# Two of eight ring slots of the weighted expert sums on TensorE

**Profiler page.** The page is one execution under the profiler, slowest core; times in us unless marked ns, Lnnn a source line. Parts: engine busy times, 40 slices in busy tenths (PEclk is TensorE's granted clock), DMA queues, the critical chain, the costliest instruction groups (busy, mean ns, idle before and its releaser), DMA issues.

```text
span 2334.4 us, 15010 instructions
## 1 busy us (share of the span) xinstructions
PE 809.4 (35%) x4865; PEld 529.4 (23%) x4865; DVE 1618.8 (69%) x1873; ACT 126.9 (5%) x246; POOL 1263.6 (54%) x713
## 2 busy tenths in 40 slices
PE   5799999976998991000000000010000000000000
PEld 0266677633664770000000000010000000000000
DVE  0302000110005789999999999999998999999998
ACT  1100001110002011000000000000000000000100
POOL 0000232460000437678767777878887677777764
PEclk7899999998999995555555555555555555555555
DMA  9956798996667879999999998999999999999996
GB/s 390 398 216 232 261 394 315 359 405 261 237 249 288 361 310 422 409 408 422 422 374 392 379 403 359 419 422 422 421 422 423 376 386 422 360 390 384 403 392 271
DMA packets 132271, 850.79 MB, mean 364 GB/s; under 512 B 16432, under 2 KB 20656, under 8 KB 37504
## 3 DMA queue, kind: packets, MB, share of 16 engines
q0 software_dynamic: 101520, 671.43, 70.6%
q1 hardware_dynamic: 30704, 178.81, 19.9%
HBM read 844.90 MB, written 5.28 MB: 364 GB/s over the span
## 4 chain that ended last, share of the span: by engine, by line
PE 27%; issue 23%; DVE 20%; POOL 18%; DMA 10%; DVEq 1%; ACT 1%; SPq 0%; POOLq 0%; ACTq 0%
PE PS L647 20%; POOL ring L324 18%; DVE ring L1340 7%; DMA ring<-peer_u,uidx 4%; DMA ring<-w_ada 3%; PE PS L573 2%; DVE mixT L1353 2%; DMA ring<-peer_v,uidx 1%; PE PS L673 1%; DMA ring<-cache_v,pg_i 1%; DVE uT L1353 1%; DVE uT L1284 1%; DVE mixT L1286 1%; DVE uT L1282 1%; DVE mixT L1234 1%
## 5 line engine op out<-in xcount | busy, mean ns | idle before, releaser
L324 POOL DMA_INDIRECT ring<-peer_u,uidx x288 | 561.2, 1949 | 430.4 <-DVE uidx L1292 242.7
L324 POOL DMA_INDIRECT ring<-peer_v,uidx x288 | 578.8, 2010 | 212.8 <-DVE uT L1353 123.4
L1340 DVE SCALAR_TENSOR_TENSOR ring<-ring,uT 128x2048 f32<-128x2048 f32 x288 | 646.8, 2290 | 40.1 <-DMA ring<-peer_u,uidx 36.3
L925 PE MATMUL PS<-cst,uT 128*128 128x128 f32 x32 | 7.2, 418 | 1172.8 <-DVEq L1407 1172.8
L647 PE MATMUL PS<-hT,ring 128*128 128x288 f32 x1536 | 381.7, 408 | 1.6 <-DMA ring<-w_pq 1.6
L1353 DVE SCALAR_TENSOR_TENSOR uT<-ring,uT 128x2048 f32<-128x2048 f32 x144 | 338.0, 2347 | 8.2 <-DVE uT L1401 1.3
L1353 DVE SCALAR_TENSOR_TENSOR mixT<-ring,uT,mixT 128x2048 f32<-128x2048 f32 x144 | 337.9, 2346 | 0.0
L647 PEld LDWEIGHTS PS<-hT,ring 128*128 128x128 f32 x1536 | 288.9, 190 | 100.9 <-issue 23.9
L925 PEld LDWEIGHTS PS<-cst,uT 128*128 128x128 f32 x32 | 6.5, 227 | 1173.2 <-DVEq L1407 1173.2
L324 POOL DMA_INDIRECT ring<-cache_k,pg_i x64 | 60.0, 937 | 144.3 <-PE PS L673 108.7
L647 PE MATMUL PS<-mixT,ring 128*128 128x288 f32 x512 | 128.4, 409 | 0.0
(11 more groups left out here) (232 smaller groups left out, 790.3 us busy)
## 6 DMA issues: line engine op xcount, KB each, us to landing
ring<-w_ada SPq DMA_DIRECT2D x96, 1024.0 KB, 8.9
ring<-w_in SPq DMA_DIRECT2D x32, 1024.0 KB, 5.4
ring<-w_out SPq DMA_DIRECT2D x16, 1024.0 KB, 5.0
ring<-w_pq SPq DMA_DIRECT2D x16, 1024.0 KB, 9.0
ring<-peer_u,uidx POOLq DMA_INDIRECT x288, 13.3
ring<-peer_v,uidx POOLq DMA_INDIRECT x288, 10.1
xT<-x_t SPq DMA_DIRECT2D x1, 2304.0 KB, 27.3
kv_out<-uT SPq DMA_DIRECT2D x1, 2304.0 KB, 11.1
```

What stands on the lines that cost most here:

```text
L324: pool.indirect_dma_start(out=ring[:, r, width * m:width * (m + 1)], out_offset=None, in_=table, in_offset=bass.IndirectOffsetOnAxis(ap=in ...
L1340: v.scalar_tensor_tensor(ring[:, r, :], ring[:, r, :], 1.0, h2n[:, t, :], ALU.mult, ALU.mult, accum_out=act[:, bass.ds(i * len(slots) + (c ...
```

**Timings so far.**

- median of 3 executions: 2336.74 us (2333.58 to 2338.74)
- the profiled execution: 2336.24 us, its span 2334.4 us
- busy in the span: VectorE 1618.8 us (69%), GpSimd 1263.6 us (54%), TensorE 809.4 us (35%), ScalarE 126.9 us (5%)
- moved by DMA: 850.79 MB, mean 364 GB/s
- granted clock of TensorE, mean: 0.676

**Computes.**

```python
top, sel = lax.top_k(cand, PEER_TOPK)
eidx = jnp.take_along_axis(cidx, sel, axis=-1)
gate = jax.nn.softmax(top, axis=-1)
act = jax.nn.gelu(jnp.einsum('td,thkd->thk', hb, u_tab[eidx]), approximate=False)
wts = gate * act
return jnp.einsum('thk,thkd->td', wts, v_tab[eidx])
```

**Change tried.** Slots 3 and 7 of each round of an x phase (`PE_SLOTS`) are no longer added by VectorE. For each of them ScalarE makes a 128 x 128 diagonal matrix of the slot's weights (the identity times a scale per partition), one buffer `spread_w` per slot of the round, and TensorE multiplies it with the slot in four matmuls of 512 columns that accumulate in PSUM banks 0 to 3. The last of the four releases the slot. Four matmuls of zeros open the accumulation of a tile and four close it (`sum_edge`). VectorE keeps slots 0, 1, 2, 4, 5 and 6, its two accumulators alternating over these six, and after its own addition of the two it adds the PSUM banks, waiting for `pe_summed`, before it tells `f_ready`. The parts of `choose` stay after every two rounds. ScalarE's loop stands ahead of the exponentials of the next tile's gates.

```diff
@@ -197,6 +197,7 @@
     gate2 = mF[:, 2064:2096]
     fsum = mF[:, 2096:2224]
     fsq = mF[:, 2304:4352]
+    spread_w = [mF[:, 4352 + P * n:4352 + P * (n + 1)] for n in range(2)]
 
     def sem(name):
         return nc.alloc_semaphore(name)
@@ -233,7 +234,11 @@
     uidx_ready, act_ready, gelu_ready, f_ready, fT_done, fT_kept, y_ready = map(sem, (
         "uidx_ready", "act_ready", "gelu_ready", "f_ready", "fT_done", "fT_kept", "y_ready"))
 
+    wgt_ready, spread_ready, pe_summed = sem("wgt_ready"), sem("spread_ready"), sem("pe_summed")
+
     UNITS = 2 * HEADS
+
+    PE_SLOTS = (3, 7)
 
     OUT_FILLS = (15, 15, 6, 4)
     TILE_ROWS = (P, P, NS_TOK)
@@ -533,6 +538,13 @@
             n = P if t < 2 else NS_TOK
             a.wait_ge(act_ready, t + 1)
             fn(gel[:, 0:n], act[:, 0:n], ACT.Gelu).then_inc(gelu_ready, 1)
+            ph = PLAN[f"x{t}"]
+            a.wait_ge(wgt_ready, t + 1)
+            with a.Fori(0, ph.rounds) as i:
+                for m, r in enumerate(PE_SLOTS):
+                    a.wait_ge(used[r], i + ph.used0)
+                    fn(spread_w[m], ident, ACT.Copy,
+                       scale=wgt[:, bass.ds(i * SLOTS + r, 1)]).then_inc(spread_ready, 1)
             if t < 2:
                 exp_gates(t + 1)
 
@@ -915,11 +927,33 @@
         turn_h2(2)
         pe.wait_ge(sc_read, 4)
         key_scores(1)
+        def sum_edge(opening):
+
+            for c in range(4):
+                last = mm(PS[:, c, :], cst[:, C_MASK:C_MASK + P], cst[:, 0:512], start=opening, stop=not opening,
+                          skip_group_check=True)
+            if not opening:
+                last.then_inc(pe_summed, 1)
+
+        spread_before = 0
         for t, rows in enumerate(TILE_ROWS):
 
-            pe.wait_ge(f_ready, t + 1)
+            ph = PLAN[f"x{t}"]
             if t == 0:
                 pe.wait_ge(h2n_kept, 3)
+            pe.wait_ge(wgt_ready, t + 1)
+            sum_edge(True)
+            with pe.Fori(0, ph.rounds) as i:
+                for m, r in enumerate(PE_SLOTS):
+                    pe.wait_ge(spread_ready, i * 2 + (spread_before + m + 1))
+                    arrived(pe, ph, r, i)
+                    for c in range(4):
+                        last = mm(PS[:, c, :], spread_w[m], ring[:, r, 512 * c:512 * (c + 1)],
+                                  start=False, stop=False, skip_group_check=True)
+                    last.then_inc(used[r], 1)
+            spread_before += 2 * ph.rounds
+            sum_edge(False)
+            pe.wait_ge(f_ready, t + 1)
             if t < 2:
                 for k in range(KC):
                     last = nc.tensor.transpose(psum_flat[:, rows * k:rows * (k + 1)],
@@ -1345,11 +1379,12 @@
 
             ph = PLAN[f"x{t}"]
             with dve.Fori(i0, i1) as i:
-                for r in range(SLOTS):
+                mine = [r for r in range(SLOTS) if r not in PE_SLOTS]
+                for n, r in enumerate(mine):
                     arrived(dve, ph, r, i)
-                    acc = fsq if r % 2 else h2n[:, t, :]
-
-                    dve.wait_ge(used[(r - 2) % SLOTS], i + (ph.used0 + (1 if r >= 2 else 0)))
+                    acc = fsq if n % 2 else h2n[:, t, :]
+
+                    dve.wait_ge(used[mine[n - 2]], i + (ph.used0 + (1 if n >= 2 else 0)))
                     v.scalar_tensor_tensor(acc, ring[:, r, :], wgt[:, bass.ds(i * SLOTS + r, 1)],
                                            acc, ALU.mult, ALU.add).then_inc(used[r], 1)
 
@@ -1400,10 +1435,13 @@
             n = P if t < 2 else NS_TOK
             own(v.tensor_tensor(wgt[:, 0:n], gate.rearrange("p h n -> p (h n)") if t < 2 else gate2, gel[:, 0:n],
                                 ALU.mult))
+            dve.sem_inc(wgt_ready, 1)
             spread(lambda i0, i1: expert_sums(t, i0, i1), PLAN[f"x{t}"].rounds, [choose(t + 1)] * 7 if t < 2 else [])
-            for r in (6, 7):
+            for r in (5, 6):
                 dve.wait_ge(used[r], PLAN[f"x{t}"].used0 + PLAN[f"x{t}"].rounds)
             own(v.tensor_tensor(h2n[:, t, :], h2n[:, t, :], fsq, ALU.add))
+            dve.wait_ge(pe_summed, t + 1)
+            own(v.tensor_tensor(h2n[:, t, :], h2n[:, t, :], psum_flat[:, 0:D], ALU.add))
             dve.sem_inc(f_ready, 1)
         for _ in finish(2):
             pass
```

**Predicted.** VectorE's work was taken to bound x0 and x1, the gathers afterwards. Gathers to x1's end (2087), handover and u2 (2188.9), x2 and final add (2267.9), the rest 13.6: span 2281.5, plus 1.8 outside, 2283 us; range 2270 to 2312.

**Outcome.** New time over old: 0.982, so faster.

The changed kernel takes 2293.71 us (median of 4, 2291.67 to 2296.23) against 2335.51 us of the kernel before: a ratio of 0.982, 95% interval 0.9803 to 0.9837. It is faster by 42 us or 1.8%; forecast were 2283 us, 53 us less. A second session gave 2292.97 us and a ratio of 0.9813 (0.9796 to 0.983). The profiled execution took 2291.67 us, its span 2289.9.

The account below looks back on a forecast made before the run.

Parts of the forecast that it names:

- The bound: In x0 and x1: VectorE's sums and choose parts need 345.8 us where gathers need 318; afterwards the DMA bounds.
- The gathers' time: From M, the last product of tile 0: 256 slots at 2.484 us each, 635.9 us, to the last product of tile 1.
- all 31.9 us of the stretch lost: Tile 0's last product to tile 1's: 667.8 us before the change against 635.9 by gathers alone, the difference taken as loss.
- the two places where I had left the DMA a margin of under 1 us: Longest choose part: DMA restarts at 28.8 us, queue lasts to 28.6; handover after x0: T + 18.2 against T + 18.7.
- The handover: End of each x stage: VectorE waits for TensorE's last and closing matmuls, adds PSUM, goes on 12.1 us after last landing T.
- TensorE's time per slot: Four matmuls per slot in the x stages: 3.7 to 6 us at a mixed clock, hidden under 9.9 us between slots.
- The rival in which every burst is cold: TensorE at the low clock in every burst, 7.1 us per slot, 14.0 at each end: 2295 to 2297 us; chance 0.26.
- u2, x2 and the tail: After x1: u2 unchanged at 89.8 us, then x2 bound by its gathers, TensorE's 9.5 us, the add, and 13.6 us unchanged.
- The sum's last remark: The total rests most on 2.484 us per gathered slot; 1% in it moves the time by 6 us.
- Dry parts: Rival in x0 and x1: choose parts still leave the DMA dry, 15 us per tile, 2313 us; chance 0.16.
- TensorE as the bound: Rival in the x rounds: TensorE slots over 10.8 us make the kernel slower, some 2420 us at 12 us; chance 0.06.
- Nothing gained: Rival in the expert sums: the DMA rate itself drops there to 387 or 388 GB/s, about 2340 us; chance 0.03.

Follow-up runs that it names:

- The 15 parts in the kernel before: Kernel before the change, with choose(1) and choose(2) cut into 15 parts, one per round, in place of 7: 2337.5 us against 2339.03, ratio 0.9998.
- half of the offload: Changed kernel with TensorE taking slot 3 only instead of slots 3 and 7, VectorE seven slots: 2291.58 us, ratio 0.9813.

**Why the prediction was right, and by how much it missed.**

**The bound.** Right: VectorE's own work in x0 and x1. The 15 parts in the kernel before brought nothing, half of the offload brought everything, and x0 and x1 now run at 420 and 419 GB/s.

**The gathers' time.** Right in the main, and the term that was mis-sized. From M to the last product of tile 1 I had 635.9 us and about 1 of restarts; it took 643.4, some 6 us more. I had called all 31.9 us of the stretch lost, and they weren't: in it the output of tile 0 leaves, 1 MB on the same DMA engines, 2.5 us at 422 GB/s, before and after alike. Then there are the two places where I had left the DMA a margin of under 1 us. GpSimd's timeline at the first part of x0, with windows there (GpSimd's busy time, clock, DMA share, GB/s), then two behind the handover:

```profile
1175.34 0.93 POOL L329 DMA_INDIRECT ring<-peer_v,uidx  x1 [3.45 <-PE PS L951]
1183.55 2.80 POOL L329 DMA_INDIRECT ring<-peer_v,uidx  x1 [7.28 <-DVE uT L1388]
...
1185.00:1190.00 5.00, 4.39 (x3) 0.78 0.96 359
1190.00:1195.00 5.00, 4.39 (x3) 0.54 1.02 375
...
1467.00:1468.00 1.00, 0.69 (x2) 0.85 0.64 139
1468.00:1469.00 1.00, 1.00 (x1) 0.50 0.70 205
```

At the part GpSimd waits 7.28 us, not the 12.91 of the earlier trace rows, and GB/s drops to 359 and 375, not to nothing: about 1.5 us. At the handover the DMA is at 139 and 205 GB/s in 1467 to 1469 us. I had it refilled at T + 18.2 against a queue that lasts to T + 18.7, T being 1449.6; it fell short from about T + 17. With the two windows of 20 us around it at 390 and 401 GB/s that is about 2.5 us. The 18.7 rests on 1.2 us from the end of a transfer to its being told, for which no run here has a number.

But these 4 us of missing traffic aren't 4 us of time. All that the DMA moved from M to the last product of tile 1, in the changed kernel, and then in the run with slots 1 and 5 and 15 parts:

```profile
DMA packets 38961, 269.76 MB, mean 419 GB/s; under 512 B 4114, under 2 KB 6162, under 8 KB 6162
y_out<-xT SPq DMA_DIRECT2D x1, 1024.0 KB, 43.1
...
DMA packets 39120, 270.89 MB, mean 422 GB/s; under 512 B 4136, under 2 KB 6184, under 8 KB 6184
```

The second has 422 GB/s in the mean, so next to nothing was short, and still took 642.2 us: as far as single executions tell, the two shortages are worth 1.2 us. 256 slots and the output are 269.5 MB, so 1.4 MB more, 3.3 us of traffic, went to slots that had not landed yet. In the changed kernel that is 0.3 MB. Why the landings lag further behind the bytes when nothing is short is open. So of the some 6 us 2.5 are the output's, worked out from its size, about 1 the shortages', and some 3 have no cause shown.

**The handover.** Right to 0.4 us: forecast T + 12.1 for VectorE's next product; after x0 it is 1461.77 - 1449.58, 12.2, and after x1 12.5. The burst of slot and closing was put at 9.3 and took 9.3 (1449.6 to 1458.9) and 10.0 (2263.96 to 2274.0).

**TensorE's time per slot.** 3.7 to 6 us forecast, 5.1 to 6.7 measured in nearly all slots, the granted clock 0.73 and 0.74. The rival in which every burst is cold (at the lower level) throughout is refuted by the bursts: each would take 7.1 us. The time alone would not have done it. Its 2295 to 2297 us are nearer to the measured 2293.7 than my 2283 are. The Trainium skill (TensorE: Matmul & The Clock Gate, HAM oscillation) describes a clock that falls between bursts split by DMA waits; here the trace agrees in part: the burst shown starts at 0.50 but ends at the upper level, and with the doubled matmuls most of the stretch has the upper one (0.92).

**u2, x2 and the tail.** u2: forecast 89.8, measured 89.9. First x2 sum to the last landing: forecast 66.9, measured 68.0 (2195.96 to 2263.96, the start of TensorE's burst). From there to the end 25.7 forecast, 25.9 measured.

**Together.** Span forecast 2281.5, measured 2289.9, 8.4 us more: +6.4 in x0 and u1, +2.7 in x1 and its handover, +1.4 from u2 on, -2.2 because M came earlier. The median lies another 2 us above the profiled execution. The sum's last remark was wrong: 1% in the 2.484 us moves 384 + 23 slots, 10 us and not 6. But the rate isn't behind the miss: the full slices of u1 have 421 to 423 GB/s before and after.

**The rivals.** Dry parts: in missing traffic they exist at 1 to 2 us per tile, not 15. With slots 1 and 5 they cost 3.5 and 7.4 us more up to T. TensorE as the bound: not at twice its work. Nothing gained: no.

**What to carry to other kernels.**

When two resources are both nearly full, find which one waits for the other stage by stage; taking work from the first is worth its distance to the second and little beyond, so take the least that reaches it, and only in the stages where it is the bound. In a ring that several engines release, the place of a slow engine's slots counts by what stands at the phase's ends and at the interruptions: a slot that lands while the interrupted engine is away is free, and a last slot left to the fast engine shortens the handover (7.5 us instead of 12.2), which counts only where the next stage waits for it; in the medians with short parts that gain is not seen. When a lost time is to be won back from a link, first subtract the other traffic that uses it, and take a shortage in its rate for lost time only when a run without the shortage is faster.

**What the runs showed of the hardware.**

Twice the matmul passes took 1.33 times the busy time of TensorE (246 against 185 us in the same 313 us of x0, 504 against 257 instructions), with a granted clock of 0.92 instead of 0.73: with bursts every 9.9 us, added work partly paid for itself.

A DMA share near 1 isn't full rate. In u2 of the changed kernel, while GpSimd issues one gather per product (2.21 us) into a queue that has just run empty:

```profile
2115.00:2120.00 5.00, 4.39 (x3) 0.50 1.00 387
2120.00:2125.00 5.00, 4.08 (x4) 0.50 1.00 382
```

The share is 1.00 in both windows, GB/s is 387 and 382, against 421 at the same share in the 5 us behind them, when GpSimd has issued ahead. I read the GB/s for the rate since. That the short queue is what makes it slower is my reading; it was not tried.
